# Expert-choice layer: VectorE block transposes in place of TensorE transposes, and gate/up in two column passes

**Profiler page.** How to read it: one execution, slowest core, us unless ns; L and a number is a source line. 1 busy time by engine, 2 the same in 40 slices (tenths; PEclk the granted TensorE clock), 3 DMA queues, 4 the chain that set the end, 5 groups by cost and what they waited for, 6 DMA issues and landing times. The chain is left out here.

```text
span 4396.9 us, 65132 instructions
## 1 busy us (share of the span) xinstructions
PE 4222.6 (96%) x25176; PEld 2345.8 (53%) x25177; DVE 1547.7 (35%) x2837; ACT 1087.2 (25%) x1863; POOL 277.4 (6%) x326
## 2 busy tenths in 40 slices
PE   9999999998999899989997999999999997999998
PEld 6555446777445688854554444444444454444443
DVE  4564564443432322233856110101556444111013
ACT  1364223444210011111653000000356331000002
POOL 0000002222000011010000000000000000000000
PEclk9999999999999899999998999999999998999999
DMA  2301155332422499950124788888411245888886
GB/s 87 155 24 32 38 212 140 90 92 63 136 101 77 168 382 366 350 210 20 39 79 176 254 320 308 324 307 319 154 34 38 73 172 187 320 308 323 308 320 244
DMA packets 411748, 807.84 MB, mean 184 GB/s; under 512 B 140945, under 2 KB 276113, under 8 KB 378641
## 3 DMA queue, kind: packets, MB, share of 16 engines
q1 hardware_dynamic: 382496, 704.01, 45.9%
q0 software_dynamic: 16848, 61.35, 4.7%
q10 hardware_dynamic: 12192, 39.46, 2.2%
HBM read 682.77 MB, written 121.63 MB: 183 GB/s over the span
## 5 line engine op out<-in xcount | busy, mean ns | idle before, releaser
L3181 PE MATMUL ec0e_pg<-ec_wg,ec0e_xT 128*128 128x512 f32 x1024 | 442.1, 593 | 1.6 <-ACT ec0e_xT L3261 1.6
L3181 PE MATMUL ec1e_pg<-ec_wg,ec1e_xT 128*128 128x512 f32 x1024 | 442.2, 593 | 1.6 <-ACT ec1e_xT L3261 1.6
L3181 PEld LDWEIGHTS ec0e_pg<-ec_wg,ec0e_xT 128*128 128x128 f32 x1024 | 194.8, 190 | 245.9 <-issue 245.9
L3181 PEld LDWEIGHTS ec1e_pg<-ec_wg,ec1e_xT 128*128 128x128 f32 x1024 | 194.8, 190 | 245.9 <-issue 245.9
L3209 PE MATMUL ec1e_py<-late_wd,ec1e_hidT 128*128 128x512 f32 x512 | 226.2, 595 | 3.6 <-ACT ec1e_hidT L3237 3.6
L3209 PE MATMUL ec0e_py<-late_wd,ec0e_hidT 128*128 128x512 f32 x512 | 226.2, 595 | 3.6 <-ACT ec0e_hidT L3237 3.6
L3538 PE MATMUL lrui_pA<-lrui_xT,lrui_w 128*128 128x512 f32 x512 | 221.3, 593 | 1.4 <-DVE lrui_xT L3691 1.4
L785 PE MATMUL front_pz<-h_h_all,h_w 128*128 128x512 f32 x480 | 209.5, 594 | 3.2 <-PEq L91 3.2
L3232 ACT ACTIVATE ec0e_sg<-ec0e_pg 128x512 f32<-128x512 f32 x32 | 19.1, 597 | 591.7 <-PE ec0e_pg L3181 591.7
L3232 ACT ACTIVATE ec1e_sg<-ec1e_pg 128x512 f32<-128x512 f32 x32 | 19.1, 598 | 591.2 <-PE ec1e_pg L3181 591.2
L3538 PEld LDWEIGHTS lrui_pA<-lrui_xT,lrui_w 128*128 128x128 f32 x512 | 97.4, 190 | 124.0 <-issue 124.0
(11 more groups left out here) (692 smaller groups left out, 6521.5 us busy)
## 6 DMA issues: line engine op xcount, KB each, us to landing
ec_wg<-in_moe_w_gate_up_dram SPq DMA_DIRECT2D x256, 1024.0 KB, 6.5
late_wd<-in_moe_w_down_dram SPq DMA_DIRECT2D x256, 512.0 KB, 4.5
moe_wb<-in_w_dram SPq DMA_DIRECT2D x32, 1024.0 KB, 12.1
h_h_all<-in_w_dram SPq DMA_DIRECT2D x32, 1024.0 KB, 13.1
yb<-mlaa_zero SPq DMA_DIRECT2D x1, 16384.0 KB, 43.1
moe_w2b<-in_w_dram SPq DMA_DIRECT2D x16, 1024.0 KB, 12.7
mixed_mixT<-in_w_dram SPq DMA_DIRECT2D x16, 1024.0 KB, 11.9
yb<-ahead_rows ACTq DMA_DIRECT2D x32, 512.0 KB, 7.3
```

Source lines behind the costliest of these rows:

```text
L3181: return nc.tensor.matmul(pg[:, b, :], xT[:, k, :], wg[:, k, b * HALF:(b + 1) * HALF], start=k == 0, stop=k == KD - 1)
```

**Timings so far.**

| | before |
|---|---|
| median of 3 runs | 4397.13 us (4396.46 to 4398.4) |
| span of the profiled execution | 4396.9 us |
| TensorE busy | 4222.6 us (96%) |
| VectorE busy | 1547.7 us (35%) |
| ScalarE busy | 1087.2 us (25%) |
| mean granted TensorE clock | 0.985 |
| DMA moved | 807.84 MB, mean 184 GB/s |

**Computes.**

```python
def expert_choice_moe(x, w_router, w_gate_up, w_down):
    B, S, _ = x.shape
    cap = CAPACITY_FACTOR * S // N_EXPERTS_2          # 128
    aff = jax.nn.softmax((x @ w_router).astype(jnp.float32), axis=-1)
    gates, idx = lax.top_k(jnp.swapaxes(aff, 1, 2), cap)
    bi = jnp.arange(B)[:, None, None]
    xs = x[bi, idx]
    g, u = jnp.split(jnp.einsum('becd,edf->becf', xs, w_gate_up), 2, axis=-1)
    out = jnp.einsum('becf,efd->becd', jax.nn.silu(g) * u, w_down) * gates[..., None].astype(x.dtype)
    return jnp.zeros_like(x).at[bi, idx].add(out)
```

**Patch.** TensorE no longer transposes inside the loop. `turn` makes a 128x512 half of the transposed array with sixteen VectorE transposes of 32-partition stripes (four 32x32 blocks each), straight from SBUF to SBUF; the first expert's rows are still transposed by TensorE. Gate and up run as two passes over the 8 k-steps, columns 0 to 511 of both, then columns 512 to 1023; a k-step's weights are released in the second pass. VectorE's order in a turn is now product and transposes of half 0, next rows half 0, product and transposes of half 1, next rows half 1.

```diff
                 def one_expert(e):
                     E.hold(x_ready, now(e))
-                    E.hold(hT_a, last(e))
-                    E.hold(hT_v, last(e))
+                    E.hold(hid_ready, last(e, 2))
                     def quarter(k, b):
                         return nc.tensor.matmul(pg[:, b, :], xT[:, k, :], wg[:, k, b * HALF:(b + 1) * HALF], start=k == 0, stop=k == KD - 1)
                     for k in range(KD):
                         E.hold(wg_in[k], now(e, 16))
                         quarter(k, 0)
                         m = quarter(k, 2)
-                        if k < KD - 2:
-                            quarter(k, 1)
-                            quarter(k, 3).then_inc(g_used, 1)
                     m.then_inc(half_psum, 1)
-                    for k in (KD - 2, KD - 1):
+                    for k in range(KD):
                         quarter(k, 1)
                         quarter(k, 3).then_inc(g_used, 1)
-                    turn_hid(0)
-                    if more:
-                        E.hold(x_in, e * 16 + 32)
-                        turn_x()
                     E.hold(y_ready, last(e))
                     for k in range(KD):
-                        if k == 2:
-                            turn_hid(1)
                         E.hold(wd_in[k], now(e, 16))
                         if k == 0:
-                            E.hold(hT_a, now(e))
+                            E.hold(hT_first, now(e))
                         if k == KD // 2:
-                            E.hold(hT_v, now(e))
+                            E.hold(hT_last, now(e))
...
-                def keep_x():
-                    nc.vector.tensor_copy(xT[:, :, :], pt[:, :].rearrange("p (k t) -> p k t", k=KD)).then_inc(x_ready, 1)
+                def turn(dst, src, half):
+                    blocks = src[:, half * HALF:(half + 1) * HALF].rearrange("p (k q c) -> p k q c", q=4, c=32)
+                    for g in range(4):
+                        for q in range(4):
+                            m = nc.vector.transpose(dst[32 * q:32 * q + 32, 4 * half:4 * half + 4, 32 * g:32 * g + 32], blocks[32 * g:32 * g + 32, :, q, :])
+                    return m
+
+                def turn_x(e, half):
+                    if half:
+                        V.hold(g_used, now(e, KD))
+                        turn(xT, xg, half).then_inc(x_ready, 1)
+                        V.hold(x_ready, now(e + 1))
+                        dve.sem_inc(x_taken, 1)
+                    else:
+                        V.hold(x_in, e * 16 + 32)
+                        V.hold(g_used, now(e, KD, KD // 2))
+                        turn(xT, xg, half)
                 def gated(e, half):
                     V.hold(silu, now(e, 2, half + 1))
-                    V.hold(h_psum, last(e, 2, half + 1))
                     cols = slice(half * HALF, (half + 1) * HALF)
                     nc.vector.tensor_tensor(hid[:, cols], sg[:, cols], pg[:, 2 + half, :], ALU.mult).then_inc(hid_ready, 1)
-
-                def keep_hid(e):
-                    V.hold(h_psum, now(e, 2, 2))
+                    V.hold(hid_ready, now(e, 2, half + 1))
                     V.hold(d_used, last(e, KD))
-                    nc.vector.tensor_copy(hidT[:, 4:8, :], pg[:, 2, :].rearrange("p (k t) -> p k t", k=4)).then_inc(hT_v, 1)
+                    turn(hidT, hid, half).then_inc(hT_last if half else hT_first, 1)
...
                     for half in range(2):
                         gated(e, half)
-                    V.hold(g_used, now(e, KD))
-                    V.hold(x_psum, now(e + 1))
-                    keep_x()
-                    keep_hid(e)
+                        turn_x(e, half)
```

More of the change, by code:

```diff
@@ L3077, in choice_phase @@
         py = ph.ps("py", [P, D])
-        names = "ic_ready x_first x_late x_psum x_ready g_used half_psum silu hid_ready h_psum hT_a hT_v d_used y_ready sent added".split()
-        (ic_ready, x_first, x_late, x_psum, x_ready, g_used, half_psum, silu, hid_ready, h_psum, hT_a, hT_v, d_used, y_ready, sent,
-         added) = [ph.sem(n) for n in names]
+        names = "ic_ready x_first x_late x_taken x_ready g_used half_psum silu hid_ready hT_first hT_last d_used y_ready sent added warmed".split()
+        (ic_ready, x_first, x_late, x_taken, x_ready, g_used, half_psum, silu, hid_ready, hT_first, hT_last, d_used, y_ready, sent,
+         added, warmed) = [ph.sem(n) for n in names]
         names = "rows_in old_in at_ready at_f sum_done nm_ready sq_done ms_ready root o_ready rows_ready fix_ready fix_out".split()
@@ L3120, in _ @@
                         G.hold(ic_ready, i * 2 + (u + 3))
-                        G.hold(x_psum, i * 2 + (u + 2))
+                        G.hold(x_taken, i * 2 + (u + 2))
                         gather(v)
@@ L3131, in _ @@
                 pool.wait_ge(ic_ready, E2 + 1)
-                pool.wait_ge(x_psum, E2)
+                pool.wait_ge(x_taken, E2)
                 gather(1)
@@ L3149, in _ @@
             def _(pe):
-                E.open(half_psum, x_psum)
-                E.open(h_psum, n=2)
+                E.open(half_psum)
                 E.open(g_used, d_used, n=KD)
[L3154 to L3157, removed]
                 stay_awake(nc, pg[:, 0, 0:P], ident, 6)
@@ L3163, in _, with one_expert @@
                         t = nc.tensor.transpose(pt[:, k * P:(k + 1) * P], xg[:, k * P:(k + 1) * P], ident[:, :])
-                    t.then_inc(x_psum if h else x_first, 1)
+                    t.then_inc(x_taken if h else x_first, 1)
                 pe.wait_ge(x_late, 1)
[L3166 to L3174, removed]
+                def one_expert(e):
                     E.hold(x_ready, now(e))
-                    E.hold(hT_a, last(e))
-                    E.hold(hT_v, last(e))
+                    E.hold(hid_ready, last(e, 2))
                     def quarter(k, b):
@@ L3212, in _ @@
                 with pe.Fori(0, LAST) as e:
-                    one_expert(e, True)
-                one_expert(LAST, False)
+                    one_expert(e)
+                one_expert(LAST)
                 if not end:
@@ L3219, in _ @@
             def _(act):
-                A.open(hT_a)
+                A.open(warmed)
                 A.open(silu, n=2)
                 def top(e):
-                    nc.scalar.activation(warm[:, :], ident[:, 0:1], ACT.Silu)
+                    A.hold(warmed, last(e))
+                    nc.scalar.activation(warm[:, :], ident[:, 0:1], ACT.Silu).then_inc(warmed, 1)
                 def silu_half(e, half):
@@ L3232, in silu_half @@
                     nc.scalar.activation(sg[:, half * HALF:(half + 1) * HALF], pg[:, half, :], ACT.Silu).then_inc(silu, 1)
-                def keep_hid(e):
-                    A.hold(h_psum, now(e, 2, 1))
-                    A.hold(d_used, last(e, KD))
-                    nc.scalar.copy(hidT[:, 0:4, :], pg[:, 0, :].rearrange("p (k t) -> p k t", k=4)).then_inc(hT_a, 1)
                 def sums(t):
@@ L3252, in squares @@
                     else:
-                        act.wait_ge(x_psum, E2 + 1)
+                        act.wait_ge(x_taken, E2 + 1)
                     nc.scalar.activation(xg[:, :], tile(t), ACT.Square, bias=small[:, t, 1:2], accum_out=small[:, t, 2:3]).then_inc(sq_done, 1)
@@ L3258, in roots @@
                     nc.scalar.activation(small[:, t, 4:5], small[:, t, 3:4], ACT.Sqrt).then_inc(root, 1)
-                act.wait_ge(x_psum, 2)
+                act.wait_ge(x_taken, 2)
                 nc.scalar.copy(xT[:, 4:KD, :], pt[:, HALF:D].rearrange("p (k t) -> p k t", k=4)).then_inc(x_late, 1)
@@ L3277, in _ @@
                 silu_half(LAST, 1)
-                keep_hid(LAST)
                 for t in range(MIDDLE):
@@ L3297, in _ @@
             def _(dve):
-                V.open(hT_v, x_ready, y_ready)
+                V.open(hT_first, hT_last, x_ready, x_taken, y_ready)
                 V.open(hid_ready, n=2)
```

**Estimate beforehand.** TensorE was taken to set the pace in the expert loops; 57 us saved there less 8 us for the last experts gave 49 us net, so 4348 us, range 4331 to 4378.

**Outcome.** The kernel now needs 0.7% less time.

| | before | after |
|---|---|---|
| median, runs taken together on one chip | 4397.76 us (4396.46 to 4399.58, 4 runs) | 4368.91 us (4363.58 to 4371.66, 4 runs) |
| span of the profiled execution | 4396.9 us | 4361.4 us |
| TensorE busy | 4222.6 us | 4170.4 us |
| VectorE busy | 1547.7 us (35%) | 2092.9 us (48%) |
| mean granted TensorE clock | 0.985 | 0.983 |

The ratio of the times is 0.993, with a 95% interval of 0.9918 to 0.9942: 28.9 us less, faster by 0.7%. This is most of the reason why the traces show a difference of 35.5 us where the medians show 28.9.

A forecast was written before the change was run, and what follows sets the result against it.

The forecast's parts named there:

- 57 from the loops: Two expert loops of 15 full periods each: 30 x 1.9 us of transposes taken off TensorE, 57 us saved.
- 8 for the tails: Last expert of each loop: 4 us charged per loop for block transposes among layer-norm work on VectorE, 8 in all.
- Each expert loses 1.9 us of TensorE time.: Expert loops: sixteen transposes and their turnovers leave TensorE, 1.9 us of the 43.37 us period; the remaining records need 41.4.
- A block transpose takes about 0.29 us, sixteen take 4.7 us, and the second half of hid just fits.: VectorE, end of gate/up: product 1.9 us plus 4.7 us of transposes, 6.6 us, before the fifth down step at 6.9 us.
- The rival that would have made the change slower: Loops: block transposes cost 0.45 us, sixteen 7.2; TensorE waits 2.2 us per expert; about 4414 us; chance of slower 0.09.
- The weights come later but in time.: Loops: first weight block freed at 15.5 us instead of 3.5; at 309 GB/s all land by about 43 us, early enough.
- I charge 4 us per loop for the last expert.: Last expert of each loop: 32 transposes (9 us) stand among layer-norm work on VectorE; charged 4 us per loop.

**Why the prediction was right in direction and 21 us too low.**

The forecast was 4348 us, in a range of 4331 to 4378; the change measured 4368.9, 28.9 us below before instead of 49. The main cause of the gain: TensorE sets the pace of 30 loop periods, and the transposes it no longer makes shorten each from 43.37 to 41.74 us, 49 us in all. (That the forecast's net was 49 us too is chance: it was 57 from the loops less 8 for the tails.) The main cause of the part that was lost: in the last expert of each loop, which shares VectorE with the layer norm, VectorE sets the pace, and its 32 block transposes there lengthen the two stretches behind the loops by 15 us. With TensorE transposing the last expert's `hid` again, and nothing else changed, the kernel took 4351.5 us, 17.4 us less, and the traces show the two stretches 14.7 us shorter.

- **"Each expert loses 1.9 us of TensorE time."** Right in its mechanism, a little too much in size. The matmuls' 41.4 us were right; the period is 41.74 because TensorE waits 0.29 us per expert for the second half of `hidT`. The 1.63 us gained per period in place of 1.9 make 8 us of the 57 that were summed.
- **"A block transpose takes about 0.29 us, sixteen take 4.7 us, and the second half of hid just fits."** One takes 0.303 us and sixteen in a row 5.05 us, 0.32 us apiece from start to start. It did not fit: from the last gate matmul the product took 1.71 us (1.9 forecast), then came 0.26 us to the first transpose, 5.04 us of transposes and 0.15 us until TensorE went on, 7.16 us against a deadline of 6.87. So the margin of 0.3 us became a wait of 0.29 us, by the transposes' longer time (0.34 us) and by the two hand-overs (0.41 us), which the sum did not have. The rival that would have made the change slower, 0.45 us apiece, fell.
- **"The weights come later but in time."** Right. Loads that stood still at the end of the first pass (2 GB/s) ran at 383 to 430 GB/s behind it, above the 309 GB/s with which the prediction reckoned, and TensorE waited for no weight. The two passes alone, with the transposes left on TensorE, moved nothing: 4398.9 us against 4398.4, ratio 1.0001 (0.9992 to 1.0011).
- **"I charge 4 us per loop for the last expert."** This is the step that failed, as a mis-sized term: the traces show 7.2 and 7.9 us. The prediction saw that 9 us of transposes (10.1 measured) stand among layer-norm work, but charged less than half of them, as if VectorE had room there. It has almost none (busy 21.73 of 24 us in loop two): behind the first sixteen it keeps ScalarE waiting 5.96 us for the next mean, and almost every VectorE operation up to the end comes later. An insertion into the engine that ends the chain should be charged with the greater part of its length, here about three quarters. In loop one it also made TensorE wait 4.01 us and the granted clock fall to 0.50, which the prediction did not have; there TensorE was not what the next layer waited for.
- **What stays open.** Both terms together give 49 - 15 = 34 us, and the traces differ by 35.5 (1.4 us of it ahead of the first loop), but the medians differ by 28.9. The changed kernel's single runs lie between 4363.6 and 4371.7 us, and the profiled one was the shortest. Where the others lost up to 8 us was not traced. Their mean granted clocks are a hint and no proof: 0.983 in the two shortest runs, 0.982 and 0.981 in the two longest.

The passes and the transposes belong together, which the prediction did not say in numbers. With the block transposes but the old order of the matmuls the kernel took 4641.8 us, 243 us more than before: half 0 is then finished only 3.4 us ahead of half 1, and TensorE waits 3.81 and 2.29 us in each expert of loop two and loses 1.7 us more behind each wait to a granted clock of 0.50; in loop one it is a little less. With the passes half 0 is ready 13.7 us ahead of half 1, and its product and 5 us of transposes run while the matmuls of the second pass go on.

The Trainium skill, in "VectorE: DVE Perf Modes", The three transpose paths, says that VectorE transposes within 32x32 blocks only. The kernel is written so, with sixteen instructions of four blocks each to a 128x512 half, and no run tries a larger block. The Trainium skill, in the same page's Rules for kernel authors, recommends TensorE for a 128x128 transpose when PSUM is a fit target. The loop shows the limit of that advice: where TensorE is the full engine and VectorE idles 13 us at a stretch, the slower path (10.1 us for a 128x1024 turn, where eight TensorE transposes and their copy took 1.04 + 1.22 us before), together with the two passes, gained 49 us on the idle engine; in the last expert, where VectorE is full, the advice held, and following it gained 17.4 us.

**What to carry to other kernels.**

Moving work from the engine that sets the pace to an idle one pays by what the first engine loses, but only if what the idle engine works on is finished early enough: here the matmuls had to be reordered so that the first half was complete 13.7 us before the second. Look for the pace-setter again in every prologue and tail; a loop body that is right for 30 turns can be wrong for the two that share the helper engine with something else. A margin as small as the error of the estimated duration (here 0.3 us), with hand-overs between engines left out, should be booked as a wait.

**What the runs showed of the hardware.**

A STREAM_TRANSPOSE of 32x128 fp32 took 299 to 309 ns, and sixteen in a row 5.05 us, 0.32 us from one start to the next: they follow each other without overlap.

A TensorE wait of 3.81 us, in loop two of the kernel with block transposes and the old order of the matmuls, cost 1.7 us more after it was over. The granted clock was still 1.00 through the wait, fell to 0.50 (1.2 instead of 2.4 GHz) about 1 us after the matmuls had resumed, and came back to 1.00 some 3 us later; the 16 records took 8.80 us instead of 7.11. The wait of 2.29 us that follows soon on it was again followed by 8.80 us, this time with the clock falling as the matmuls resumed (0.78 in the microsecond of the restart, then 0.50).

The same wait did not always cost the same. In loop one of that kernel the 16 records behind a wait of 3.81 us took 8.80 to 9.93 us, and in one of 9.90 (at 2718.34) the clock fell already within the wait. Behind waits of 2.29 us the records took 7.11 us at 2581.02 and 2679.96, and 8.80 at 2979.99. What decides it no run here shows.

In the changed kernel the wait of 4.01 us in the last expert of loop one was followed by a clock of 0.58 in the microsecond of the restart and 0.50 in the next two; the 32 records took 15.75 us, where half of a 64-record gate/up takes 13.8. In the last expert of loop two, single waits of 1.90 and 1.54 us left 16 records at 7.11 and 7.10 us.
